# A decoder layer on eight cores: all x tiles and the first GLU block moved in among the adaLN blocks, convolution taps and row blocks reordered

## The diff under test

All ten x tiles are turned among the 16 adaLN blocks, with no wait for the last of these. GLU block 0 is accumulated in all three chunks, in six banks (2 to 7); adaLN blocks and turned tiles share banks 0 and 1. The modulation of the last three tiles goes row by row. GLU 1 to 7 run block by block, and GLU 1's weights are loaded ahead of the last two adaLN blocks. Taps: two, three and two behind the chunks of each GLU block from 2 on, 10 behind K, 10 behind Q (before: 28 behind GLU, 15 behind K, 19 behind Q). The two adaLN blocks ahead of the attention have two banks. In the attention, gate rows come one block later, and the sums of the convolution stand behind the evictions of a step. The last row block of w_down gets a buffer of its own, and its order in tile 0 of the last projection is the usual one.

```diff
 def start_order():
...
-        if k in (1, 3, 4, 6, 7, 9, 10):
+        if k in (1, 2, 3, 5, 6, 7, 9, 10, 11, 12):
             out.append(("T", t))
...
 def glu_order():
-    out = [("glu", 0, 0), ("glu", 0, 1), ("glu", 1, 0), ("glu", 1, 1), ("glu", 2, 0), ("T", 7), ("glu", 2, 1), ("T", 8), ("glu", 3, 0), ("T", 9), ("glu", 3, 1)]
-    return out + [("glu", i, 2) for i in range(4)] + [("glu", i, c) for i in range(4, 8) for c in range(3)]
+    return [("glu", i, c) for i in range(8) for c in range(3)]
...
-            if b > 1 and b % 2 == 0:
+            if b > 2 and b % 2 == 1:
                 out.append(("row", v, b // 2 - 1))
...
-    late = rows(2) + [("ada", v, b) for b in range(8) for v in (3, 4)] + rows(5)
+    late = rows(2) + [("ada", v, 0) for v in (3, 4)] + [("row", 2, 3)] + [("ada", v, b) for b in range(1, 8) for v in (3, 4)] + rows(5) + [("row", 5, 3)]
...
 def ring_order():
-    out += [("glu", i) for i in range(1, 8)] + [("k",), ("v",)] + [("q", i) for i in range(4)]
+    out = out[:14] + [("glu", 1)] + out[14:]
+    out += [("glu", i) for i in range(2, 8)] + [("k",), ("v",)] + [("q", i) for i in range(4)]
...
-        out += ... if th < 2 else [("dl", k) for k in (1, 2, 5)]
+        out += ... if th < 2 else [("dl", k) for k in (1, 2)]
...
# GpSimd, behind the whole order
+            dv_in.up(e.dma_start(out=dvR[:], in_=w5[20]), "all")
+            dw_in.up(e.dma_start(out=dwR[:], in_=w5[21]), "all")
...
# SyncE
             for t in range(10):
-                if t == 7:
-                    sp.wait_ge(pe_done, ("ada", 1, 7))
...
# TensorE
-            early = [("glu", 0, c, w) for c in range(2) for w in (1, 0)]
+            early = [("glu", 0, c, w) for c in range(3) for w in (1, 0)]
...
+            def glu0_to(k, g):
+                while done[g] < k:
+                    glu0(early[0:4] if g == 0 else early[4:6], (2 * done[g], 2 * done[g] + 1))
+                    done[g] += 1
+
             for item in start_order():
                 if item[0] == "ada":
-                    ada_cols(item[1], item[2], (0, 1, 2, 3))
+                    ada_cols(item[1], item[2], (0, 1))
                     if item[1] == 0 and item[2] >= 6:
-                        while nexts < item[2]:
-                            glu0((2 * nexts, 2 * nexts + 1))
-                            nexts += 1
+                        glu0_to(item[2], 0)
+                        if tiles == 10:
+                            glu0_to(item[2], 1)
                 else:
-                    turn_x(item[1], (0, 1, 2, 3))
+                    turn_x(item[1], (0, 1))
+                    tiles += 1
...
-                ada_cols(v, b, (4,))
+                ada_cols(v, b, (4, 5))
...
# VectorE
             def modulate(g, kc):
...
+                if g:
+                    v = uT[:, kc, 1152:1280].rearrange("p (t s) -> p t s", s=16)
+                    dve.go(e.tensor_tensor(out=v, in0=v, in1=mod1[:, 1, kc, 1:17].unsqueeze(1).to_broadcast([128, 8, 16]), op=ALU.mult))
+                    dve.step(e.tensor_tensor(out=v, in0=v, in1=mod1[:, 0, kc, 1:17].unsqueeze(1).to_broadcast([128, 8, 16]), op=ALU.add), ("u", g, kc))
...
-                    if tuple(a) == (2, 2) or a[0] > 3 or tuple(a) == (3, 2):
-                        tap(2)
-                        taps = taps[2:]
+                glu(*a)
+                n = 0 if a[0] < 2 else 2 + a[1] % 2
+                tap(n)
+                taps = taps[n:]
...
-                tap(1 if c < 2 else 13)
+                tap(1 if c < 2 else 8)
...
-                    tap(1 + (c + i) % 2 if i < 3 else 2)
+                    if i < 3 or c == 0:
+                        tap(1)
...
-                for i8, c in older:
-                    sums(i8, c)
-                older, later = later, []
+                ready, older, later = older, later, []
...
+                for i8, c in ready:
+                    sums(i8, c)
```

More of the change, by code:

```diff
@@ L60, in rows @@
             out.append(("ada", v, b))
-            if b > 1 and b % 2 == 0:
+            if b > 2 and b % 2 == 1:
                 out.append(("row", v, b // 2 - 1))
-        return out + [("row", v, 3)]
-    late = rows(2) + [("ada", v, b) for b in range(8) for v in (3, 4)] + rows(5)
+        return out
+    late = rows(2) + [("ada", v, 0) for v in (3, 4)] + [("row", 2, 3)] + [("ada", v, b) for b in range(1, 8) for v in (3, 4)] + rows(5) + [("row", 5, 3)]
     conv = [("conv", i8, c, h) for i8 in CORD for c in range(3) for h in range(2)]
@@ L116, in ring_order @@
         out += [("gu", j) for j in range(*FT[th])]
-        out += [("dn", th, n, h) for n in range(4) for h in range(2)] if th < 2 else [("dl", k) for k in (1, 2, 5)]
+        out += [("dn", th, n, h) for n in range(4) for h in range(2)] if th < 2 else [("dl", k) for k in (1, 2)]
     return out
@@ L246, in emit @@
         wo_in = {k: landed(f"wo{k}_in") for k in (0, 1, 2, 4, 5)}
-        dx_in, du_in, dv_in = landed("dx_in"), landed("du_in"), landed("dv_in")
+        dx_in, du_in, dv_in, dw_in = landed("dx_in"), landed("du_in"), landed("dv_in"), landed("dw_in")
         c_in, b_in, g0_in = landed("c_in"), landed("b_in"), landed("g0_in")
@@ L364, in emit @@
         dvR = place("dvR", [128, 4096], BF16, YO + 8192)
-        gain2 = place("gain2", [128, D], F32, YO + 16384)
+        dwR = place("dwR", [128, 4096], BF16, YO + 16384)
+        gain2 = place("gain2", [128, D], F32, RING + 8192 * (SLOT[("gu", 42)] % NRING))
         bias2 = place("bias2", [128, D], F32, YO + 24576)
@@ L409, in pool_program @@
                         wo_in[k].up(e.dma_start(out=woR[k][:], in_=wo[k]), "all")
[L410 to L416, removed]
                 load(*key)
-                if key == ("ada", 0, 6):
+                if key == ("ada", 0, 5):
                     g0_in.up(e.dma_start(out=g0R[:], in_=w1[0]), "all")
@@ L437, in pool_program @@
                     dx_in.up(e.dma_start(out=dxR[:], in_=w5[16]), "all")
+            pool.wait_ge(pe_done, ("gu", 42, 0, 1))
+            pool.wait_ge(pe_done, ("gu", 43, 0, 1))
+            du_in.up(e.dma_start(out=duR[:], in_=w5[19]), "all")
+            pool.wait_ge(pe_done, ("gu", 42, 1, 1))
+            pool.wait_ge(pe_done, ("gu", 43, 1, 1))
+            dv_in.up(e.dma_start(out=dvR[:], in_=w5[20]), "all")
+            dw_in.up(e.dma_start(out=dwR[:], in_=w5[21]), "all")
         def sp_program(e):
@@ L507, in sp_program @@
             sp.wait_ge(pe_done, ("gu", 43))
-            sp.wait_ge(ring_in[SLOT[("dl", 5)] % NRING], SLOT[("dl", 5)])
+            sp.wait_ge(dw_in, "all")
             lng2_in.up(e.dma_start(out=gain2[:], in_=lngb[2:3, :].broadcast_to([128, D])), "gain")
@@ L598, in turn_x, with glu0 @@
                 turn(("T0", t), zt0[t % 2], among)
-            early = [("glu", 0, c, w) for c in range(2) for w in (1, 0)]
-            def glu0(kcs):
+            early = [("glu", 0, c, w) for c in range(3) for w in (1, 0)]
+            def glu0(units, kcs):
                 pe.wait_ge(g0_in, "all")
                 rv = g0R[:].rearrange("p (k c) -> p k c", c=256)
-                for u in early:
-                    p = ps[bank[u]] if kcs[0] else ps[take(u, (4, 5, 6, 7))]
+                for u in units:
+                    p = ps[bank[u]] if kcs[0] else ps[take(u, (2, 3, 4, 5, 6, 7))]
                     lo, hi = GCH[u[2]]
                     for kc in kcs:
-                        pe.wait_ge(dve_done, ("u", 0, kc))
+                        pe.wait_ge(dve_done, ("u", u[2] // 2, kc))
                         ins = e.matmul(p[:, 0:hi - lo], lhsT=rv[:, kc, u[3] * 128:(u[3] + 1) * 128], rhs=uT[:, kc, lo:hi], start=(kc == 0), stop=(kc == 15))
@@ L613, in glu0 @@
                         pe_done.up(ins, u)
-            nexts = 0
+            done, tiles = [0, 0], 0
+            def glu0_to(k, g):
+                while done[g] < k:
+                    glu0(early[0:4] if g == 0 else early[4:6], (2 * done[g], 2 * done[g] + 1))
+                    done[g] += 1
             for item in start_order():
                 if item[0] == "ada":
-                    ada_cols(item[1], item[2], (0, 1, 2, 3))
+                    ada_cols(item[1], item[2], (0, 1))
                     if item[1] == 0 and item[2] >= 6:
-                        while nexts < item[2]:
-                            glu0((2 * nexts, 2 * nexts + 1))
-                            nexts += 1
-                else:
-                    turn_x(item[1], (0, 1, 2, 3))
-            while nexts < 8:
-                glu0((2 * nexts, 2 * nexts + 1))
-                nexts += 1
+                        glu0_to(item[2], 0)
+                        if tiles == 10:
+                            glu0_to(item[2], 1)
+                else:
+                    turn_x(item[1], (0, 1))
+                    tiles += 1
+            for g in range(2):
+                glu0_to(8, g)
             def proj(name, i, chunks, ws, cs=(0, 1, 2)):
@@ L638, in proj @@
                             pe.wait_ge(dve_done, ("u", c // 2, kc))
```

(45 more changed lines are left out.)

## The computation

```python
mod = silu(c) @ w_ada + b_ada                       # adaLN: per sequence
sh1, sc1, g1, sh2, sc2, g2 = split(mod, 6)
u = layer_norm(x) * (1 + sc1) + sh1
q, k, v, glu_a, glu_b, gate_a, gate_b = split(u @ w_in)
q, k = rope(q), rope(k)
attn = windowed_attention(q, k, v, sinks)           # window 128, cache for the samples
conv_in = concat([conv_state, glu_a * sigmoid(glu_b)])
conv = silu(layer_norm(depthwise_conv31(conv_in)))
merged = sigmoid(gate_a) * (attn @ w_br_attn) + sigmoid(gate_b) * (conv @ w_br_conv)
x = layer_norm(ALPHA * x + g1 * (merged @ w_out))
u2 = layer_norm(x) * (1 + sc2) + sh2
x = layer_norm(ALPHA * x + g2 * ((silu(u2 @ w_gate) * (u2 @ w_up)) @ w_down))
```

## Where the time went without the edit

| what | value |
|---|---|
| time, median of 3 runs | 2220.97 us (2219.18 to 2573.4) |
| profiled execution: its own time / span of the slowest core | 2215.53 us / 2214.0 us |
| TensorE busy (PE) | 2020.7 us, 91% |
| VectorE busy (DVE) | 886.1 us, 40% |
| chain that ended last | PE 74%, DVE 13%, DMA 6%, issue 3%, ACT 3% |
| 175 to 200 us | PE 16.78 of 25, granted clock 0.78, DMA share 0.34 |
| 350 to 400 us | PE 30.12 of 50, DVE 48.31 of 50, granted clock 0.84 |
| 400 to 500 us | PE 84.12 of 100, DVE 62.06 of 100 |
| 800 to 900 us | PE 100.00 of 100 |

### Its profile

One profiled execution on the slowest core, in us unless ns is written; L12 is line 12 of the kernel. 1 busy time (PEld: TensorE's weight loads), 2 busy tenths in 40 slices (PEclk: granted clock), 3 DMA queues, 4 the chain that ended last, 5 costly groups with the idle time before them and its releaser, 6 DMA issues.

```text
span 2214.0 us, 34246 instructions; the slowest of 8 cores (2206.5 to 2214.0 us)
## 1 busy us (share of the span) xinstructions
PE 2020.7 (91%) x14196; PEld 1185.3 (54%) x14196; DVE 886.1 (40%) x1576; ACT 428.2 (19%) x755; POOL 89.0 (4%) x171
## 2 busy tenths in 40 slices
PE   1277998689899999999998999999999999999997
PEld 1244565556665666665445666544666654566643
DVE  1424899576647212214883111233111124311178
ACT  1312000245545111110564000000000000000012
POOL 1000000000000000000000000000000000000000
PEclk9998999799999999999999999999999999999999
DMA  9995844559952347339335645332475424453432
GB/s 184 206 192 102 131 69 75 83 105 171 171 106 64 58 81 134 73 58 209 146 121 114 129 119 153 77 68 53 89 134 98 77 39 76 77 95 67 88 113 114
DMA packets 36263, 238.95 MB, mean 108 GB/s; under 512 B 4904, under 2 KB 7464, under 8 KB 8496
## 3 DMA queue, kind: packets, MB, share of 16 engines
q0 software_dynamic: 24944, 171.60, 44.3%
q1 hardware_dynamic: 11168, 65.17, 9.1%
HBM read 388.02 MB, written 25.70 MB: 187 GB/s over the span
## 4 chain that ended last, share of the span: by engine, by line
PE 74%; DVE 13%; DMA 6%; issue 3%; ACT 3%; DVEq 0%; SPq 0%; ACTq 0%; POOLq 0%
PE quad L559 57%; PE quad L641 5%; DMA xs<-xin 5%; PE quad L740 4%; PE quad L823 4%; DVE Y L1172 2%; DVE tW L1357 1%; DMA ring<-wa 1%; PE quad L569 1%; DVE XR L1475 1%; ACT mergedT L1036 1%; DVE tmp L1466 1%; PE quad L696 1%; DVE stats L1096 1%; DVE Y L1337 1%
## 5 line engine op out<-in xcount | busy, mean ns | idle before, releaser
L559 PE MATMUL quad<-mergedT,ring 128*128 128x384 bf16 x4224 | 689.2, 326 | 7.4 <-ACT mergedT L1036 6.0
L559 PEld LDWEIGHTS quad<-mergedT,ring 128*128 128x128 bf16 x4224 | 413.6, 98 | 282.3 <-issue 10.0
L559 PE MATMUL quad<-uT,ring 128*128 128x384 bf16 x1536 | 252.1, 326 | 0.0
L559 PE MATMUL quad<-ring,hT 128*128 128x512 bf16 x1152 | 249.0, 379 | 0.0
L559 PEld LDWEIGHTS quad<-uT,ring 128*128 128x128 bf16 x1536 | 150.2, 98 | 99.6 <-issue 0.4
L641 PE MATMUL quad<-uT,ring 128*128 128x384 bf16 (+2 forms) x1152 | 194.8, 332 | 1.4 <-DMA ring<-w 1.4
L559 PEld LDWEIGHTS quad<-ring,hT 128*128 128x128 bf16 x1152 | 112.7, 98 | 135.7
L1436 DVE TENSOR_TENSOR hT<-quad,tA 128x384 bf16<-128x384 f32 x66 | 36.8, 558 | 305.9 <-PE quad L559 299.2
L641 PEld LDWEIGHTS quad<-uT,ring 128*128 128x128 bf16 x1152 | 113.1, 98 | 81.9 <-issue 4.2
L1436 DVE TENSOR_TENSOR hT<-quad,tB 128x384 bf16<-128x384 f32 x66 | 36.8, 558 | 298.4 <-PE quad L559 298.4
L1059 ACT ACTIVATE tA<-quad 128x384 f32<-128x384 f32 x66 | 32.5, 492 | 550.0 <-PE quad L559 550.0
(11 more groups left out here) (192 smaller groups left out, 1914.4 us busy)
## 6 DMA issues: line engine op xcount, KB each, us to landing
ring<-w POOLq DMA_DIRECT2D x76, 1024.0 KB, 10.3
ring<-wa POOLq DMA_DIRECT2D x48, 1024.0 KB, 16.1
ring<-wgt POOLq DMA_DIRECT2D x16, 1024.0 KB, 10.2
xs<-xin SPq DMA_DIRECT2D x10, 1024.0 KB, 14.7
XS<-xin SPq DMA_DIRECT2D x9, 1024.0 KB, 4.8
x1D<-XS SPq DMA_DIRECT2D x9, 1024.0 KB, 4.3
XR<-x1D SPq DMA_DIRECT2D x9, 1024.0 KB, 6.0
ring<-wbr POOLq DMA_DIRECT2D x8, 1024.0 KB, 8.6
```

The lines of the kernel that those rows point to most:

```text
L559: ins = e.matmul(out, lhsT=lhsT, rhs=rhs, start=(i == 0), stop=(i == len(pairs) - 1))
```

## Measured

About level: a run takes 0.36% more time than it did.

The changed kernel takes 2229.76 us (median of 7 runs, lowest 2226.48) against 2220.97 us before: the ratio is 1.0036, 95% interval 1.0025 to 1.0048, so it is 8 us slower. In some runs, as in that of 2412.49 us, the four cores of one half of the chip show a lower granted clock (0.88 to 0.90 against 0.98) and take longer; every ratio here leaves such runs out.

The account below looks back on a forecast made before the run. Two stretches before 400 us were taken to decide, as TensorE is always busy from 700 us on. Gains of 6 + 12 + 3 = 21 us gave 2199 us, between 2181 and 2218 us.

Parts of the forecast that it names:

- the start: Before GLU 1: removing TensorE's late wait for x tiles 7 to 9 was to gain about 6 us.
- the taps: Ahead of the attention: spreading the convolution taps was to recover 12 of the 19.9 us TensorE waits for VectorE.
- the reordered sums, rows and banks: Reordered sums and rows and the extra PSUM bank: together perhaps 3 us gained.
- 3 us for each x tile and 5 us for the tables: Estimated delays from loads put ahead of the last adaLN blocks, helping move the last one to about 157 us.
- strongest way to a slower kernel: Start: with two PSUM banks adaLN blocks queue behind x tiles, losing 25 us; end at 2228 us; no separate chance given.
- The last row block: Last projection: the changed handling of w_down's last row block was to gain nothing.

## Review

### Why the prediction was wrong

The forecast was 2199 us, a gain of 21 us from three terms: 6 for the start, 12 for the taps, 3 for the reordered sums, rows and banks. The kernel took 2229.76 us, 0.36% slower than before.

**The main cause: the sums.** The step that failed was "the reordered sums and rows and the extra bank give perhaps 3 us": what was counted as a small gain is the loss. Moving the convolution's sums behind the evictions of an attention step makes the kernel slower by 16 to 20 us. With the sums alone put back, the changed kernel fell from 1.0036 to 0.9963 of the time before, that is by 16 us; with the sums alone moved, the old kernel rose to 1.009, by 20 us. VectorE runs its program in order, and in each step it has to wait until TensorE has done that step's adaLN block or convolution. Ahead of that wait the sums filled time that VectorE had to spare. Behind it they run when TensorE's results are already there, and the normalisation that TensorE needs next queues behind them: TensorE's waits for it rose from 4.0 to 18.6 us. The waits also came with slower matmuls: in one step TensorE waited 2.38 us, and the convolution matmuls behind that wait took 0.32 us a pair instead of 0.17 us. Over the whole attention (400.8 to 661 us before, 388.66 to 667 us after, on the slowest cores) TensorE's idle time grew from 32.3 to 43.5 us, and its busy time from 227.9 to 234.8 us for the same matmuls, at a granted clock of 0.91 instead of 0.93. The Trainium skill, "Perfetto Trace Analysis", section "Tensor Engine Instruction (MATMUL, LD_WEIGHTS)", calls VectorE's queue strictly first in, first out; the step in the trace agrees, where four sums of 2.1 us together delay an output that did not need them.

The profile before had the price of it. VectorE's waits in the attention (total us, times, longest):

```profile
DVE mod L1084 <- PE quad L569: 44.5, 24, 4.8
```

VectorE waited 44.5 us for adaLN blocks, time that sums ahead of these waits can fill, and a pair of sums takes about 1.04 us (four took 2.09 us in the step just named). There are 24 pairs, eight channel groups by three column chunks, so up to some 25 us were at stake. The prediction gave no row for its 3 us and did not ask what would stand behind the sums.

**The taps: right.** 12 us were forecast, out of a wait of 19.9 us that TensorE had ahead of the attention while VectorE worked off convolution taps. With the taps spread and nothing else changed, the old kernel took 0.9941 of its time (0.9924 to 0.9957), 13 us less, and that wait fell to 6.4 us.

**The start: direction and size off.** A gain of 6 us was forecast, from the last adaLN block at 157 us and GLU 1 at 161 us. The chip showed 169.50 us and 174.3 us, which by the forecast's own sum is a loss of 7.7 us. In the first pair of profiles Q was done 5.0 us later, the matmuls ahead of it taking 0.169 us each instead of 0.173 us; of the kernels that ran on one chip, those with the old and the new start had Q done within 0.7 us of each other. So no gain is shown. The forecast let the last adaLN block move by 20 us, 14 of them from 3 us for each x tile and 5 us for the tables, which stood on no row; it moved by 32.4 us. Two things are missing from that term. With only two PSUM banks for adaLN blocks and turned tiles, adaLN blocks behind a tile waited for that tile's eviction (79.6 us in ten waits up to 180 us). ScalarE did that eviction only behind the next tile's normalisation, which itself waited for the tile's load (31.05 us for one of them). So four banks moved most of this waiting to the tiles: the last adaLN block ran at 160.66 us, near the forecast, but GLU 1, with the third chunk of GLU block 0 then ahead of it, began only 2.8 us sooner. And the modulation of the last tiles row by row runs from 149.5 to 160.2 us on VectorE, with the eviction of an adaLN block of 149.44 us queued behind it until 160.23 us. The Trainium skill, "Perfetto Trace Analysis", section "Matmuls", advises rotating independent matmul groups through different PSUM banks, so that evictions overlap the next group; the run with four banks agrees, by those 2.8 us. The prediction named this queueing as its strongest way to a slower kernel, at 2228 us (its own terms, the start's 25 us loss against 15 us from the others, would make 2231 us). The time came out near that number, but not for that reason: that is luck.

**The last row block: taken as nothing, cost 3 to 4 us.** The load of w_down's last row block is issued right behind another one and lands 14.7 us after its issue, when TensorE has already waited 3.34 us; with the old buffer and order put back, that wait disappeared, the last projection took 108.8 us to the end instead of 111.7 us, and the ratio fell from 1.0036 to 1.0018.

Together: -13 us for the taps, about 0 for the start, +16 for the sums, +3 to +4 for the last block, which makes +6 to +7 us against 8 us measured. Two things that nearly cancel are left open. With sums and last block both put back, the attention takes 259.7 us, some 4 us more than before, and it begins at 387.7 us, 2.8 us sooner than with the spread taps alone. The later gate rows are the candidate for the first and the second bank ahead of the attention for the second; neither was tried alone.

### What to carry to other kernels

On an engine that runs in order, look at what it waits for and put work that nobody awaits ahead of that wait; behind it, the same work delays whatever comes next. When a diff only reorders an engine that is 40% busy, price each moved instruction by who waits for its successor, not by the engine's busy share. And test parts of a mixed change alone: here a gain of 13 us and a loss of 16 us were in the same diff, and the spread taps by themselves were worth more than the whole.

### What the hardware showed that was not expected

In one step of the attention short waits cost twice. TensorE waited 1.04 us for the eviction of a gate row, worked 0.6 us, and waited 2.38 us for VectorE's normalised output. The fifteen pairs of convolution matmuls behind that (256 and 128 columns) started every 0.32 us, which is 384 columns at 1.2 GHz: from 464.2 to 469.0 us the granted clock was 0.50. With the convolution's sums put back alone, TensorE waited 1.59 and 0.26 us in the same step; the granted clock stayed at 1.00, and the pairs started every 0.17 us, the rate of 2.4 GHz but for a small overhead. From one value product to the next that step took 11.07 us against 7.05 us. Of the 4.0 us between them 2.1 us are the longer wait for the output and 2.3 us the slower pairs; the wait for the gate row was 0.55 us shorter. The whole attention shows the same, more weakly: a granted clock of 0.91 in the changed kernel against 0.93 before.
